# Mixture-of-experts weights loaded as whole matrices in pairs 4 to 11, with a second layout of the token rows

**Profile.** One profiled execution on the slowest core, in us unless ns is written; L12 is line 12 of the kernel. 1 busy time (PEld: TensorE's weight loads), 2 busy tenths in 40 slices (PEclk: granted clock), 3 DMA queues, 4 the chain that ended last, 5 costly groups with the idle time before them and its releaser, 6 DMA issues.

```text
span 1046.8 us, 12083 instructions
## 1 busy us (share of the span) xinstructions
PE 975.9 (93%) x4950; PEld 423.7 (40%) x4950; DVE 253.1 (24%) x498; ACT 106.7 (10%) x166; POOL 16.1 (2%) x25
## 2 busy tenths in 40 slices
PE   9999999999999898897989898997989898999987
PEld 8675534343434242433334242434324242434322
DVE  2564442222222122212112122212112112213111
ACT  2332310001000000001000100001000100001002
POOL 1000010100000000000000000000000000000000
PEclk9999999999999999999999999999999999999999
DMA  9972799999999999999999999999999999999996
GB/s 315 403 318 95 275 378 422 410 423 428 428 429 429 426 429 428 431 427 428 428 430 428 428 430 428 430 428 428 429 430 428 428 430 428 430 422 423 421 419 232
DMA packets 47374, 421.20 MB, mean 402 GB/s; under 512 B 7409, under 2 KB 10353, under 8 KB 19826
## 3 DMA queue, kind: packets, MB, share of 16 engines
q1 hardware_dynamic: 41104, 413.94, 94.4%
q10 hardware_dynamic: 6242, 6.85, 2.1%
HBM read 419.73 MB, written 1.05 MB: 402 GB/s over the span
## 4 chain that ended last, share of the span: by engine, by line
PE 65%; DMA 32%; ACT 1%; issue 1%; DVE 1%; SPq 0%; POOL 0%; DVEq 0%; ACTq 0%; POOLq 0%
PE bank L629 64%; DMA ring<-in_w_up 29%; DMA ring<-in_w_down 2%; ACT work L587 1%; PE bank L1015 1%; DMA x<-in_x 0%; SPq L321 0%; DVE work L1098 0%; PE bank L1003 0%; DVE work L1426 0%; ACT work L471 0%; PE bank L775 0%; PE bank L643 0%; ACT work L621 0%; ACT work L614 0%
## 5 line engine op out<-in xcount | busy, mean ns | idle before, releaser
L629 PE MATMUL bank<-ring,work 128*64 128x512 f32 (+1 forms) x3208 | 748.6, 602 | 59.8 <-DMA ring<-in_w_up 41.7
L629 PEld LDWEIGHTS bank<-ring,work 128*64 128x64 f32 (+1 forms) x3208 | 257.7, 141 | 517.5 <-issue 516.9
L629 PE MATMUL bank<-work 128*32 128x32 f32 (+4 forms) x624 | 75.4, 299 | 2.1 <-POOL work L433 1.8
L1379 DVE TENSOR_SCALAR work<-bank 128x512 f32<-128x512 f32 x32 | 22.1, 692 | 209.7 <-PE bank L629 209.7
L1415 DVE COPY work<-bank 128x512 f32<-128x512 f32 x15 | 10.4, 691 | 237.6 <-PE bank L629 237.6
L629 PEld LDWEIGHTS bank<-work,hn 128*128 128x128 f32 x512 | 58.6, 192 | 12.2 <-issue 12.2
L629 PE MATMUL bank<-work,hn 128*128 128x128 f32 x512 | 61.9, 279 | 0.0
L629 PEld LDWEIGHTS bank<-work 128*32 128x32 f32 (+3 forms) x624 | 37.3, 139 | 43.3 <-issue 40.8
L1402 DVE TENSOR_SCALAR work<-bank 128x512 f32<-128x512 f32 x32 | 22.1, 692 | 94.7 <-PE bank L629 94.6
L1421 DVE TENSOR_TENSOR x<-bank,x 128x512 f32<-128x512 f32 x60 | 41.5, 692 | 11.1 <-PE bank L629 11.0
L629 PE MATMUL bank<-work,ring 128*128 128x256 f32 x192 | 42.2, 380 | 0.0
(11 more groups left out here) (150 smaller groups left out, 247.6 us busy)
## 6 DMA issues: line engine op xcount, KB each, us to landing
ring<-in_w_gate SPq DMA_DIRECT2D x56, 2048.0 KB, 26.9
ring<-in_w_up SPq DMA_DIRECT2D x52, 2048.0 KB, 26.4
ring<-in_w_down SPq DMA_DIRECT2D x50, 2048.0 KB, 26.9
ring<-in_w_up SPq DMA_DIRECT2D x22, 1024.0 KB, 26.8
ring<-in_w_down SPq DMA_DIRECT2D x20, 1024.0 KB, 8.7
ring<-in_w_gate SPq DMA_DIRECT2D x15, 1024.0 KB, 26.9
ring<-in_w_in SPq DMA_DIRECT2D x4, 2048.0 KB, 21.3
ring<-in_w_out SPq DMA_DIRECT2D x2, 2048.0 KB, 21.3
```

The source lines that it names most:

```text
L629: return pe.matmul(o, l, r, start=first, stop=last)
L1379: dve.tensor_scalar(by_row(gt, h), in_rows(bank[h][:]), LIMIT, None, ALU.min)\
```

**Timings so far.**

| what | before |
|---|---|
| median of 3 runs | 1049.39 us (1048.88 to 1049.61) |
| the profiled execution | 1048.56 us, its span 1046.8 us |
| TensorE (PE) busy | 975.9 us, 93% |
| VectorE, ScalarE busy | 253.1 us, 106.7 us |
| DMA | 421.20 MB, mean 402 GB/s; weight queue (q1) 94.4% |
| chain that ended last | PE 65%, DMA 32% |
| PE idle before the weight products | 59.8 us, of it 41.7 us for `w_up` |

**Computes.**

```python
# each token picks its top 4 of 32 experts; gate = softmax of their logits
gt = jnp.minimum(xb @ w_g[e] + b_g[e], 7.0)           # w_g, w_u, w_d: (32, 1024, 1024) float32
up = jnp.clip(xb @ w_u[e] + b_u[e], -7.0, 7.0)
act = (up + 1.0) * (gt * jax.nn.sigmoid(1.702 * gt))
y = act @ w_d[e] + b_d[e]
x = x + sum_of(gate * y)                              # then a final RMSNorm
```

**Patch.** In pairs 4 to 11 (`WIDE`) each of the six matrices of a pair comes in one transfer of 4 MB, 32 KB in one piece per partition. Partition p then holds rows 8p to 8p+7 of the matrix, where before it held rows 4p to 4p+3 of each half. So the columns of the gathered rows have to be in another order: ScalarE writes a second copy of the token rows, `hn_wide`, before pair 2 is processed, and the norm weights come in a second layout too (`g2_wide`). VectorE's reads of the gate and up results use the same new order, and wait for both halves of up. A transfer waits until the whole product eight slots wide that it overwrites has been read, and each product waits for its two whole matrices. The turned gates, down biases and the spread of the norm weights move from pair 14 to pair 10. The ring's starting slot moves from 14 to 0, with the blocks of the first stage shifted by two slots.

```diff
+WIDE = range(2, LAST - 1)
+        hn_wide = work[:, 4096:6144].rearrange("p (t n) -> p t n", t=T)
-        gatesT = xn[1][:, 0:P]
+        gatesT = const("masks")[:, 0:P]
-            return (FRONT + q // 4 * 4 + q % 2 * 2 + q % 4 // 2) % RING
+            return (q // 4 * 4 + q % 2 * 2 + q % 4 // 2) % RING
+        def wide_slot(i, m, e):
+            return (CPP * i + 2 * QUARTERS * m + QUARTERS * e) % RING
...
-                freed(p, j + 2, blocked)
+                freed(p, j // (2 * QUARTERS) * 2 * QUARTERS + 2 * QUARTERS - 1 if whole and j < RING else j + 2, blocked)
...
+            def load_wide(n, i, pair):
+                for m, name in enumerate(("w_gate", "w_up", "w_down")):
+                    for e in range(2):
+                        slot = wide_slot(i, m, e)
+                        freed(n * 2 + i, 2 * QUARTERS * (m + 1) - 1, False)
+                        sp.dma_start(ring[:, slot:slot + QUARTERS].rearrange("p s r n -> p (s r n)"),
+                                     A[name][0, sp.snap(pair * 2 + e)].rearrange("(p r) n -> p (r n)", r=KC))\
+                          .then_inc(landed[slot // 2], 16)
...
-            with sp.Fori(1, LAST) as n:
+            with sp.Fori(1, WIDE[0]) as n:
                 for i in range(2):
                     load_pair(n, i, n * 2 + i)
+            with sp.Fori(WIDE[0], WIDE[-1] + 1) as n:
+                for i in range(2):
+                    load_wide(n, i, n * 2 + i)
+            with sp.Fori(WIDE[-1] + 1, LAST) as n:
+                for i in range(2):
+                    load_pair(n, i, n * 2 + i, i == 0)
...
+            for t in range(T):
+                of = hn[:, t, :].rearrange("p (q r k two) -> p q two r k", q=2, r=NEAR, two=2)
+                to = hn_wide[:, t, :].rearrange("p (two r q k) -> p q two r k", q=2, r=NEAR, two=2)
+                for q in range(2):
+                    for half in range(2):
+                        act.copy(to[:, q, half], of[:, q, half]).then_inc(sem("wide_ready"), 1)
+            dma(spare[0:1, :], A["norm_f_g"].rearrange("(o d) -> o d", o=1), "normf_in")
...
+            def wide_product(n, i, m, b0, lhs, operand, between={}):
+                for k in range(QUARTERS):
+                    if k in between:
+                        between[k]()
+                    if k == 0:
+                        for e in range(2):
+                            j = 2 * QUARTERS * m + QUARTERS * e
+                            pe.wait_ge(landed[wide_slot(i, m, e) // 2], landed_at(n, i, j))
+                    if k % 2 == 0:
+                        operand(k // 2)
+                    for nh in range(NH):
+                        for c in range(ROWS * k, ROWS * (k + 1)):
+                            part(i, m, k, b0, lhs, nh, c, [wide_slot(i, m, e) + k for e in range(2)])
...
+            pair_steps(WIDE[-1], 0, WIDE[-1] * 2, {2: turn_gates}, {0: down_biases, 2: spread_gain}, wide=True, next_wide=True,
+                       spread=True)
+            pair_steps(WIDE[-1], 1, WIDE[-1] * 2 + 1, wide=True)
...
-            pair_steps(LAST, 0, PAIRS - 2, {2: turn_gates}, {0: down_biases, 2: spread_gain}, True)
+            pair_steps(LAST, 0, PAIRS - 2, late=True, past_wide=True)
...
+            def half_rows(a, b, h, wide):
+                if wide:
+                    return a.rearrange("p (c two k) -> p two c k", two=2, c=KC)[:, h], wide_rows(b)
+                return by_row(a, h), in_rows(b)
...
-                    dve.wait_ge(sem("up_read"), p * 2 + h + 1)
+                    dve.wait_ge(sem("up_read"), p * 2 + (2 if wide else h + 1))
```

More of the change, by code:

```diff
@@ L157, in hybrid_hgrn2_pool_moe @@
         expo2 = small("expo2", 8)
+        g2_wide = expo2
         ssb, rstdb, rstdc = small("ssb", 4), small("rstdb", 2), small("rstdc", 2)
@@ L189, in slot_of, with landed_at @@
             q = CPP * i + j
-            return (FRONT + q // 4 * 4 + q % 2 * 2 + q % 4 // 2) % RING
-        def landed_at(n, i, j):
+            return (q // 4 * 4 + q % 2 * 2 + q % 4 // 2) % RING
+        def wide_slot(i, m, e):
+            return (CPP * i + 2 * QUARTERS * m + QUARTERS * e) % RING
+        def landed_at(n, i, j, past_wide=False):
             unit = (CPP * i + j) // 4 * 2 + j % 2
-            return 16 * (unit // UNITS + 1) + n * (16 * CPP // UNITS)
+            count = 16 * (unit // UNITS + 1) + n * (16 * CPP // UNITS)
+            return count - len(WIDE) * (16 * CPP // UNITS) if past_wide and unit % 2 else count
         BACK = FRONT - RING + 1
@@ L254, in w_out_half @@
         def w_out_half(s):
-            return ring[:, 2 * s:2 * s + 2].rearrange("p s c n -> p (s c) n")
+            return ring[:, 2 * s + 2:2 * s + 4].rearrange("p s c n -> p (s c) n")
         def front_block(s):
-            return ring[:, 2 * s:2 * s + 2].rearrange("p s c n -> p (s c n)").rearrange("p (c n) -> p c n", c=KC)
+            return ring[:, 2 * s + 2:2 * s + 4].rearrange("p s c n -> p (s c n)").rearrange("p (c n) -> p c n", c=KC)
         def overflowed(eng):
@@ L275, in in_rows, with wide_rows @@
             return a.rearrange("p (q k r) -> p q r k", r=NEAR, k=P)
+        def wide_rows(a):
+            return a.rearrange("p (k c) -> p c k", c=KC)
         def lvl(b, half):
@@ L334, in load @@
                         if len(halves) == 2:
-                            fill_unit(p, i, g + e, src, blocked)
+                            fill_unit(p, i, g + e, src, blocked, whole)
                         for j in halves[:len(halves) % 2]:
@@ L340, in _, with load_pair @@
                 load(i, i, lambda j, rows: chunk(i, j, rows), kept_aside, BY_HALF, i == 0)
-            def load_pair(n, i, pair):
+            def load_wide(n, i, pair):
[6 more added lines that the diff above has]
+                          .then_inc(landed[slot // 2], 16)
+            def load_pair(n, i, pair, whole=False):
                 def src(j, rows):
@@ L347, in src @@
                     return expert_rows(w[0, e], ROWS * (j % (2 * QUARTERS) // 2), rows)
-                load(n * 2 + i, i, src)
+                load(n * 2 + i, i, src, whole=whole)
             def fill_second(p, i, j, src):
@@ L483, in _ @@
             dma(rbias[:], A["router_b"].to_broadcast([P, E]), "rest_in")
+            act.wait_ge(sem("squared"), 1)
+            dma(g2_wide[:], A["norm2_g"][0].rearrange("(p r) -> p r", r=KC), "rest_in")
             for b in range(2):
@@ L520, in _ @@
                 act.activation(sigg[:, t, :], bank[t][:], ACT.Sigmoid).then_inc(sem("g_sig"), 1)
-            act.wait_ge(sem("rest_in"), 96)
+            act.wait_ge(sem("rest_in"), 112)
             for g in range(HEADS):
@@ L591, in _ @@
             over = overflowed(act)
-            with act.Fori(0, LAST) as n:
+            with act.Fori(0, WIDE[0] - 1) as n:
                 for i in range(2):
                     pair_steps(n, i, n * 2 + i)
-            aside_used(act, 3)
-            dma(xn[0][0:1, :], A["norm_f_g"].rearrange("(o d) -> o d", o=1), "normf_in")
-            aside_used(act, 4)
+            for k in (3, 4):
+                aside_used(act, k)
+            for t in range(T):
[5 more added lines that the diff above has]
+            dma(spare[0:1, :], A["norm_f_g"].rearrange("(o d) -> o d", o=1), "normf_in")
+            with act.Fori(WIDE[0] - 1, WIDE[-1]) as n:
+                for i in range(2):
+                    pair_steps(n, i, n * 2 + i)
             act.wait_ge(sem("gatesT_done"), 1)
             act.copy(gatesT, bank[4][:, 0:P]).then_inc(sem("gatesT_ready"), 1)
-            pair_steps(LAST, 0, PAIRS - 2, True)
-            pair_steps(LAST, 1, PAIRS - 1)
+            pair_steps(WIDE[-1], 0, WIDE[-1] * 2, True)
+            pair_steps(WIDE[-1], 1, WIDE[-1] * 2 + 1)
+            with act.Fori(WIDE[-1] + 1, BODIES) as n:
+                for i in range(2):
+                    pair_steps(n, i, n * 2 + i)
             act.wait_ge(ring_read, AHEAD + FRONT + PAIRS * CPP)
@@ L732, in _ @@
             tokens_first(4, "g_done", {(0, 1): 5, (0, 3): 6, (0, 5): 7, (0, 7): 8})
-            pe.wait_ge(sem("rest_in"), 96)
+            pe.wait_ge(sem("rest_in"), 112)
             pe.wait_ge(sem("consts_in"), 16)
@@ L830, in gather_tile, with gather @@
                         ins.then_inc(sem("gathered"), 1)
-            def gather():
+            def gather(wide=False):
                 for c in range(KC):
                     for t in range(T):
-                        ins = mm(bank[6 + c // 4][:, c % 4 * P:(c % 4 + 1) * P], hn[:, t, c * P:(c + 1) * P],
-                                 pick[:, t, :], t == 0, t == T - 1)
+                        rows = (hn_wide if wide else hn)[:, t, c * P:(c + 1) * P]
+                        ins = mm(bank[6 + c // 4][:, c % 4 * P:(c % 4 + 1) * P], rows, pick[:, t, :], t == 0, t == T - 1)
                     if c % 4 == 3:
@@ L881, in turn_gates @@
             def turn_gates():
-                pe.wait_ge(sem("added"), ADDED + PAIRS * 4 - 8)
```

(95 more changed lines are left out.)

12 lines of the change are left out of this document (6 added, 6 removed).

**Outcome.** Slower: a run takes 1.7% more time than it did.

The changed kernel takes 1066.09 us (1064.79 to 1071.60, 4 runs) against 1049.50 us before (1048.88 to 1050.19, 4 runs): a ratio of 1.0166, 95% interval 1.0143 to 1.0190. It is slower by 16.6 us, outside the predicted range.

What follows compares the result with a forecast made beforehand. The DMA queue was taken to bound pairs 4 to 14, at 429 GB/s. From 1049.4 us, 3.6 us off for larger transfers and 0.4 us back for pair 10 gave 1046.2 us, range 1042.8 to 1050.5.

Steps and rivals of the forecast that it cites:

- That large transfers move faster: Weight queue, eight whole-matrix pairs: 32 KB pieces gain 0.8% over 16 KB, about 3.6 us of 470 us.
- I expect no stall, though the margin shrinks to 2 to 4 us: Refills of the two buffers: issued about 4 us before the queue runs dry, margin down from some 20 us, no stall.
- The slow clock after a pause: TensorE after a pause: a slow quarter takes 8.78 against 7.09 us, using 1.7 us of the refill margin.
- The way to the other side: Longer pauses cost clock or transfers start late; queue idles 0.5 us in 24 products, +12 us, 1057.8 us; slower 0.17.
- The move of the turned gates, down biases and norm weights from pair 14 to 10: 4 us of TensorE work moved to pair 10: covered by TensorE's pauses, nothing gained, 0.4 us back in the sum.
- The tail: End of the kernel: the last product waits for its weights anyway, so work moved out of pair 14 gains nothing.

**Why the prediction was wrong.**

**The main cause.** The whole-matrix transfers turned the ring into two buffers, each refilled only when a whole product has been read, and these refills were issued too late. Call the time from the issue of a product's transfers to the landing of the product before it the lead. From the landing of up in pair 8 to the end of its reading TensorE took 16.8 us (9.1 + 0.4 + 7.1, and short waits) of the 19.4 us that the weights of down take, so the gate transfers of pair 9 had 2.6 us of lead, where the kernel before had some 20. They landed 21.9 us after down instead of 19.4, and the pair took 60.8 us instead of 58.3. Two experiments show this from both sides. With the same 4 MB transfers and waits, but 12 of the 32 matmuls of each product left out so that nearly all leads grew to 7 us or more, the kernel took 1048.5 us instead of 1066.1. With all the work kept and TensorE's pauses unchanged, but each matrix in two transfers of 2 MB issued half by half, 7 us or more ahead, it took 1052.0 us. Late refills cost about 17.6 us.

Is it the lead, or the size of the transfers? The first product of pair 12 answers this, for its 2 MB transfers wait for a whole product too (`whole` in the diff). When they went out 3.9 us ahead, they landed 21.3 us after the product before instead of 19.6; in the kernel with up made shorter, those of up in pair 12 went out 2.5 us ahead and landed 22.1 us after. So small transfers issued late lose as much.

**That large transfers move faster: right.** From 422 GB/s with 8 KB pieces and 429 with 16 KB the prediction put 32 KB at 0.8% more, 3.6 us (0.8% of its 470 us is 3.8). Where nothing starved, the queue held 431 to 432 GB/s over 450 us and a pair took 58.27 us against 58.75: 3.8 us in eight pairs. The Trainium skill, page "DMA: Bandwidth & Descriptors", section "Where 436 GB/s comes from", puts the ceiling of the 16 ports into SBUF at 435 GB/s; the trace agrees, with 432 where nothing starved, so little more is to be had from the rate. For transfers between HBM and SBUF the same section of the Trainium skill names a tighter limit, about 358 GB/s; with one core at work the queue moved 432 here, and the measurement decides.

**"I expect no stall, though the margin shrinks to 2 to 4 us": this step failed.** The margin itself was nearly right: the gates of pairs 6 to 10 had 1.8 to 3.1 us. The prediction had taken any positive margin for enough. But a margin has to cover the start of the transfer and the spread of the DMA engines at the end of the one before. The gate transfers of pair 9 went out at 624.37, and their first packets began 0.95 us later. By then ten of the sixteen engines had ended down's transfer: in the trace's packets they end between 624.6 and 626.5, though the landing counts from the last, at 626.95. And the first packets of the late refill took 1.9 us each instead of 1.21 (12 that started between 625.3 and 625.7). By this account no engine would have gone idle with about 3.3 us of lead: 0.95 for the start, 1.9 from the first engine's end to the last's, 0.4 to the landing (an estimate from this one landing). The Trainium skill, page "DMA: Bandwidth & Descriptors", section "Why a DMA increments its semaphore by 16 and not by 1", says that the engines of one transfer finish independently and that only the full count means landed; the trace agrees, and shows how far apart they can end: for up in pair 5 fifteen engines ended by 425.9 and the last at 428.3, and it landed 21.8 us after gate although its lead was 4.1 us.

How much lead is enough has no sharp answer. In the five profiled executions with 4 MB transfers (the changed kernel and four variants of it) 110 landings can be read, from down in pair 4 to down in pair 11. Late is here what lands more than 19.4 us after the product before. With leads of 1.8 to 3.2 us 22 of 23 products landed 0.5 to 2.7 us late. With 3.2 to 4.8 us 9 of 28 were more than 0.2 us late, the worst by 2.4. With more than 4.8 us it was 6 of 57, the worst by 0.8. In two cases the refill went out behind the landing, and 5.2 and 5.5 us were lost.

**The slow clock after a pause: the size was nearly right, its weight was not.** The prediction gave the slow half 1.7 us and let the margin absorb it. In pair 8 it was 2.0 us (9.1 against 7.1, at a mean granted clock of 0.78), after a pause of 5.7 us, and all of it came off a lead already too short. When idle matmuls filled the pause before up, the half took 7.1 us, the pair 58.3 us, and the kernel 1059.7 us instead of 1066.1. When only up was made 3.5 us shorter, TensorE waited for down instead, down got the slow half, and the up transfers were the late ones: 1055.3 us.

**The way to the other side was named, and sized too small.** The prediction named it: the queue idles half a microsecond in each of 24 products, 12 us, which gave 1057.8 us. The real loss was 17.6 us, and it was uneven: in the profiled execution the gates of pairs 6 to 10 landed 0.5, 0.9, 1.6, 2.5 and 2.4 us late, that of pair 11 5.5 us, and up in pair 5 2.4 us; the others were at most 0.8 us late. It had been given too low a chance.

**The move of the turned gates, down biases and norm weights from pair 14 to 10.** Predicted were 0.4 us lost and nothing gained, since TensorE's pauses would cover it. They did not in the trace: pair 10 took 64.1 us from gate to gate, its neighbour 60.7, since the gate transfers waited for the longer up and went out 1.5 us after the landing of down. With the work back in pair 14 the kernel took 1064.7 us, 1.4 us less, which its interval does not separate from none. The tail gained nothing, as said.

**The sum.** 3.8 us gained by the larger pieces, 17.6 us lost by late refills and 2.7 us by something else make +16.5; 16.6 us were measured. The first term is read from a trace, the other two are differences of medians. The landings of the two profiled executions, 17.3 us apart, say where: 0.7 us arose before gate of pair 4 (347.84 against 347.15), 14.9 us from there to down of pair 11 (813.12 against 797.52), and 1.7 us at the first product of pair 12.

The 2.7 us is what the kernel with two transfers per matrix lost with its queue at the old rate, and its cause stays open. In its profiled execution gate of pair 4 landed 2.2 us later than before, but in the changed kernel only 0.7 us later, and with every product shortened 0.4 us earlier. Two of its later products also landed 1.5 us late with leads of 20 us; in the kernel before none did. Whether the other order of rows, the shifted slots or the extra loads at the start cause any of this was not tried.

**What to carry to other kernels.**

A buffer that is refilled in one piece must be free well before the queue runs dry: subtract the whole compute time, slow stretches after a pause included, from the time of the transfer in flight, and ask for about 5 us or more here, not for a positive number. Larger pieces give a small gain that could be forecast (0.8% from 16 to 32 KB), while the lead they take may cost several times that. If a coarse transfer is wanted, make the release fine first: the refill by halves kept the full rate of its 2 MB transfers even with products that waited for everything.

**What the runs showed of the hardware.**

A queue that has run dry does not resume at full rate. In pair 5 of the changed kernel the gate transfers went out at 446.36. Fifteen engines had ended down's transfer by 445.3, and one went on until 447.8. Three windows (us, busy us of PE, PEld, DVE, ACT and POOL, clock, DMA share, GB/s; a packet counts, with its bytes and its whole time, where it starts):

```profile
445.25:447.25 2.00, 2.00 (x15) 1.30 (x12) 1.05 (x2) 0.00 (x0) 0.00 (x0) 1.00 0.08 33
447.25:447.75 0.50, 0.50 (x7) 0.50 (x7) 0.50 (x2) 0.00 (x0) 0.00 (x0) 1.00 3.77 983
449.20:449.70 0.50, 0.50 (x7) 0.50 (x6) 0.00 (x0) 0.00 (x0) 0.00 (x0) 1.00 2.42 1049
```

For two microseconds hardly a packet starts. The first packets of gate began about 0.9 us after the issue. In the second window 15 packets of 32 KB start, and their times add up to 3.77 x 16 x 0.5 = 30.2 us: 2.0 us each. In the third, one round later, 16 packets take 1.21 us each, the time of an undisturbed stream, and so it stays. Up of pair 5 and this gate landed 21.8 and 20.0 us after the product before, 2.9 us more together than two undisturbed ones.

A pause of TensorE costs clock in the half product that follows, but its length alone does not tell how much: after 5.7 us of waiting the half took 9.09 us at a mean granted clock of 0.78, after 7.8 us 9.72 at 0.72, after 5.5 us 8.43 at 0.84, after 4.2 us 9.60 at 0.73, and after 1.6 us 7.09 at 1.00. The lower clock had no effect on the time where the refills were early: with a mean granted clock of 0.84 over 450 us the queue still moved 431 GB/s in the kernel with every product shortened.
